# Ten of 32 MLP weight pieces are read from the f32 source for every tile, cast while they are loaded

**Profiler page.** The page is one execution under the profiler, slowest core; times in us unless marked ns, Lnnn a source line. Parts: engine busy times, 40 slices in busy tenths (PEclk is TensorE's granted clock), DMA queues, the critical chain, the costliest instruction groups (busy, mean ns, idle before and its releaser), DMA issues.

```text
span 3388.1 us, 48390 instructions; the slowest of 8 cores (3344.9 to 3388.1 us)
## 1 busy us (share of the span) xinstructions
PE 3175.6 (94%) x15719; PEld 1469.7 (43%) x15719; DVE 1501.0 (44%) x2931; ACT 840.8 (25%) x1253; POOL 833.9 (25%) x787
## 2 busy tenths in 40 slices
PE   4999789889986899999999999999999999999998
PEld 2454344334433344444444444444444444444443
DVE  4544341443666443443445455344656554412123
ACT  1221121231211132330024344103545430110000
POOL 0000000261000134441015566201677750000000
PEclk9999899889998899999999999999999999999999
DMA  9899998689997489997463453636353445543333
GB/s 205 152 162 162 146 154 138 126 135 109 124 160 181 120 191 218 205 212 252 149 221 147 151 192 136 236 149 233 130 187 142 176 161 205 181 161 155 149 149 125
DMA packets 191620, 566.34 MB, mean 167 GB/s; under 512 B 10128, under 2 KB 149520, under 8 KB 162320
## 3 DMA queue, kind: packets, MB, share of 16 engines
q1 hardware_dynamic: 62304, 420.59, 37.2%
q0 software_dynamic: 97008, 96.50, 24.7%
q10 hardware_dynamic: 32064, 46.14, 4.0%
HBM read 613.51 MB, written 121.70 MB: 217 GB/s over the span
## 4 chain that ended last, share of the span: by engine, by line
PE 77%; DMA 11%; DVE 6%; issue 4%; SPq 1%; ACT 1%; DVEq 0%; ACTq 0%; POOL 0%; POOLq 0%
PE ps L951 26%; PE ps L936 23%; PE ps L728 8%; PE ps L742 6%; PE ps L803 4%; PE ps L776 4%; DMA wring<-wb_ff 3%; PE ps L892 3%; PE ps L894 3%; DMA xin<-x_own 2%; DMA MTs<-mst 2%; DMA W<-w_in 1%; DMA wsTf<-wsT 1%; PE ps L789 1%; PE ps L718 1%
## 5 line engine op out<-in xcount | busy, mean ns | idle before, releaser
L936 PE MATMUL ps<-h2T,wring 128*128 128x512 bf16 x4096 | 949.2, 380 | 15.8 <-DMA wring<-wb_ff 11.3
L951 PE MATMUL ps<-wring,aT 128*128 128x512 bf16 x4096 | 929.9, 380 | 4.0 <-DMA wring<-wb_ff 4.0
L1599 POOL TENSOR_TENSOR acc<-acc,Pb 128x512 f32<-128x512 f32 (+3 forms) x608 | 670.9, 1103 | 556.9 <-ACT Pb L1017 294.1
L1234 DVE SCALAR_TENSOR_TENSOR Tb<-ps,Fqb 128x512 f32<-128x512 f32 (+3 forms) x640 | 416.5, 651 | 631.4 <-PE ps L776 528.6
L936 PEld LDWEIGHTS ps<-h2T,wring 128*128 128x128 bf16 x4096 | 400.7, 98 | 498.7 <-issue 28.7
L951 PEld LDWEIGHTS ps<-wring,aT 128*128 128x128 bf16 x4096 | 399.7, 98 | 479.4 <-issue 13.4
L1017 ACT ACTIVATE Pb<-Tb,NEGF 128x512 bf16<-128x512 f32 (+3 forms) x512 | 348.7, 681 | 558.0 <-DVE Tb L1234 499.2
L728 PE MATMUL ps<-hT,W 128*128 128x512 bf16 x2048 | 467.6, 385 | 5.9 <-ACT uT L994 3.5
L742 PE MATMUL ps<-W,hT 128*128 128x512 bf16 x1536 | 359.4, 391 | 19.3 <-DVE kst L1221 13.5
L1489 DVE TENSOR_TENSOR x<-ps,x 128x512 f32<-128x512 f32 x256 | 176.3, 689 | 363.6 <-PE ps L951 362.4
L1462 DVE TENSOR_TENSOR aT<-rtmp 128x512 bf16<-128x512 f32 x256 | 226.4, 885 | 213.6 <-ACT rtmp L1135 213.6
(11 more groups left out here) (132 smaller groups left out, 1563.7 us busy)
## 6 DMA issues: line engine op xcount, KB each, us to landing
wring<-wb_ff SPq DMA_DIRECT2D x128, 2048.0 KB, 9.6
wb_ff<-w_ff POOLq DMA_DIRECT2D x32, 2048.0 KB, 49.2
wring<-wb_out SPq DMA_DIRECT2D x16, 2048.0 KB, 12.5
W<-w_in POOLq DMA_DIRECT2D x10, 2048.0 KB, 36.3
xin<-x_own SPq DMA_DIRECT2D x16, 1024.0 KB, 18.3
x<-x_own SPq DMA_DIRECT2D x4, 4096.0 KB, 16.7
xin<-x_ext SPq DMA_DIRECT2D x14, 1024.0 KB, 11.2
out<-ost ACTq DMA_DIRECT2D x12, 1024.0 KB, 4.8
```

What stands on the lines that cost most here:

```text
L936: ins = e.matmul(ps[n % 2][:], lhsT=slot[:, c, j * 128:(j + 1) * 128], rhs=h2T[:, c, :], start=(c == 0), stop=(c == KC - 1))
L951: ins = e.matmul(ps[6 + n % 2][:], lhsT=aT[fg % 2][:, c, b * 128:(b + 1) * 128], rhs=slot[dg][:, c, 0:512], start=(c == 0), stop=(c == 15))
L1234: e.scalar_tensor_tensor(out=Tb[late(u)][g % NTB][:, 0:N], in0=ps[s_bank[s_no["S", g]]][:, 0:N], scalar=SCALE, in1=Fqb[late(u)][u % 2][:, ...
L1599: e.tensor_tensor(out=sums[:, c0:c0 + N], in0=sums[:, c0:c0 + N], in1=pb, op=ALU.add).then_inc(s_acc, 1)
```

**Starting point.**

| | before |
|---|---|
| median time | 3390.51 us |
| the profiled execution's own time | 3389.88 us |
| its span on the slowest core | 3388.1 us |
| spans of the 8 cores | 3344.9 to 3388.1 us |
| TensorE busy | 3175.6 us (94%) |
| VectorE, ScalarE, GpSimd busy | 1501.0, 840.8, 833.9 us |
| DMA issues for MLP weights | 32 casts (GpSimd), 128 ring loads (SyncE) |

**Reference program.**

```python
D_MODEL, BATCH, SEQ, D_FF = 2048, 4, 4096, 8192     # 8 attention heads and 8 gating heads of 128
def reference(x, norm_mix_g, w_in, b_f, ..., w_out, norm_ffn_g, w_ff1, w_ff2, norm_final_g):
    h = rmsnorm(x, norm_mix_g)
    z = einsum('bsd,de->bse', h, w_in)              # q, k, v, forget gates, zu, zv
    attn = forgetting_attention(q, k, v, log_sigmoid(f + b_f))   # causal
    gm = chunked_spatial_gating(zu, zv, ...)
    merged = concatenate([rmsnorm(attn, ...), rmsnorm(gm, ...)], axis=-1)
    x = x + einsum('bse,ed->bsd', merged, w_out)
    h2 = rmsnorm(x, norm_ffn_g)
    a = relu(einsum('bsd,df->bsf', h2, w_ff1))
    x = x + einsum('bsf,fd->bsd', a * a, w_ff2)
    return rmsnorm(x, norm_final_g)
```

**Change tried.** Ten of the 32 MLP pieces (every third of the cast order from its ninth on) are cast to no scratch. GpSimd loads each of them from the f32 source into its ring slot, cast to bf16 on the way, in each of the four tiles: 40 loads in the queue that does the casts. 26 casts stay, spread wider. GpSimd issues a direct load between two of its additions, at the first step whose MLP group lies past the one that frees the slot, and waits for TensorE there; SyncE passes these pieces over. In the last tile GpSimd has nothing else to do.

```diff
@@ -133,20 +133,24 @@
             cast_order += ["ff1_%d_%d" % (fg + 1, i) for i in range(4)]
         cast_order += ["ff2_%d_%d" % (fg, i) for i in range(4)]
 
+    direct = cast_order[8::3]
+    cast_order = [name for name in cast_order if name not in direct]
+
 
 
 
     ring_order = []
     done = {"op": 0, "f1": 0, "f2": 0}
-    n_slot = [0] * 5
+    n_slot, n_direct = [0] * 5, [0] * 5
     n_ring = [0]
 
     def then_piece(name, by, upto, slot=None):
         if slot is None:
             slot = n_ring[0] % 3
             n_ring[0] += 1
-        n_slot[slot] += 1
-        ring_order.append((name, slot, n_slot[slot], by, upto))
+        loads = n_direct if name in direct else n_slot
+        loads[slot] += 1
+        ring_order.append((name, slot, loads[slot], by, upto))
 
     def pieces_in_turn(names, by):
         for name in names:
@@ -497,6 +501,32 @@
         p, n = 3 * (m - m0) + j, 3 * (m1 - m0)
         return range(n_steps(tt + 1) * p // n, n_steps(tt + 1) * (p + 1) // n)
 
+    def pe_at(by, count):
+
+        tt, i = divmod(count - 1, 16 if by == "op" else 64)
+        if by == "op":
+            return tt - 1, M_ALL + i
+        fg, j = divmod(i, 16)
+        if by == "f1":
+            return tt, j if fg == 0 else 16 + 32 * (fg - 1) + j
+        if fg < NFG - 1:
+            return tt, 32 + 32 * fg + j
+        return tt, M_ALL + (16 if tt + 1 < NCH else 0) + j
+
+    direct_loads = []
+    slot_last = {}
+    for name, slot, n, by, upto in ring_order:
+        if name in direct:
+            direct_loads.append((name, slot) + slot_last[slot])
+        slot_last[slot] = (by, upto)
+
+    step_group = {}
+    for tt in range(NCH - 1):
+        for m in range(M_ALL):
+            for j in range(3):
+                for k in steps_at(tt, m, j):
+                    step_group[tt + 1, k] = m
+
     units_through = {}
     for tt in range(NCH - 1):
         for m in range(M_ALL):
@@ -512,6 +542,7 @@
         s_const, s_gconst = sem("consts"), sem("gmlp_consts")
         s_w = {name: sem("w_" + name) for name in list(w_slot) + ["f"]}
         s_ring = [sem("ring%d" % i) for i in range(5)]
+        s_direct = [sem("direct%d" % i) for i in range(5)]
         s_x = [sem("xin%d" % i) for i in range(4)]
         s_x_of = [s_x[n] if n < 4 else s_x[n % 2] for n in range(4 * NT)]
         s_kst = [sem("kst%d" % i) for i in range(2)]
@@ -590,6 +621,10 @@
             def fill_ring(upto):
                 while ring[0] < min(upto, len(ring_order)):
                     name, slot, n, by, until = ring_order[ring[0]]
+                    ring[0] += 1
+                    if name in direct:
+                        last[slot] = (by, until)
+                        continue
                     e.wait_ge(s_cast[name], 16)
                     if slot in last:
                         e.wait_ge(s_done[last[slot][0]], last[slot][1])
@@ -599,7 +634,6 @@
                         e.wait_ge(s_mm, use_done(*under[slot]))
                     e.dma_start(out=wring[slot][:], in_=pieces[name][0][:]).then_inc(s_ring[slot], 16)
                     last[slot] = (by, until)
-                    ring[0] += 1
 
             def load_unit(u):
                 qi, h, i = u // NH, u % NH, u % 2
@@ -700,7 +734,7 @@
             def piece():
                 name, slot, n, by, until = ring_order[ring[0]]
                 ring[0] += 1
-                e.wait_ge(s_ring[slot], 16 * n)
+                e.wait_ge((s_direct if name in direct else s_ring)[slot], 16 * n)
                 return wring[slot]
 
             def bank_free(n):
@@ -1574,7 +1608,7 @@
             load_w("v0")
             load_w("v1")
             e.dma_start(out=Wf[:], in_=f_src).then_inc(s_w["f"], 16)
-            cast(14, 16, 7)
+            cast(9, 16, 11)
             for name in ("q0", "q1", "u0", "u1"):
                 load_w(name)
 
@@ -1625,16 +1659,27 @@
                 u, n = items[k][0], items[k][1]
                 if n == 6 and u >= 1:
                     unit_out(u - 1)
-                if k in (8, 30, 52):
+                if k in (8, 52):
                     cast_next()
                 if k == 40:
                     load_w("z0")
             unit_out(NH - 1)
             load_w("z1")
-            cast(10, w_after["z1"] + 4, 5)
+            cast(6, w_after["z1"] + 4, 8)
+            n_direct = [0]
+
+            def load_direct(tt, m):
+
+                while n_direct[0] < len(direct_loads) and pe_at(*direct_loads[n_direct[0]][2:]) <= (tt, m):
+                    name, slot, by, count = direct_loads[n_direct[0]]
+                    n_direct[0] += 1
+                    e.wait_ge(s_done[by], count)
+                    e.dma_start(out=wring[slot][:], in_=pieces[name][1]).then_inc(s_direct[slot], 16)
+
             for qi in range(1, NCH):
                 first, n_items = tile_items[qi]
                 for k in range(n_items):
+                    load_direct(qi - 1, step_group[qi, k] - 1)
                     add_P(first + k)
                     u, n = items[first + k][0], items[first + k][1]
                     if n == 6 and u % NH >= 1:
@@ -1642,6 +1687,8 @@
                     if k % 13 == 2 and n_cast[0] < len(cast_order):
                         cast_next()
                 unit_out(qi * NH + NH - 1)
+                load_direct(qi - 1, 2 * M_ALL)
+            load_direct(NCH - 1, 2 * M_ALL)
 
     return nc
 
```

**Effect.** Slower: a run takes 1.5% more time than it did.

The changed kernel is slower: 1.0149 times the kernel before, 95% interval 1.0100 to 1.0199. Two of its four runs and one of the four of before fell in a state in which cores of one die were granted a lower clock; ratio and comparison use the others (3437.74 and 3448.66 us, median 3443.2 us, against 3389.32 to 3399.64 us). The profiled executions are 3437.74 us after (span 3436.2) and 3389.88 us before (span 3388.1).

The account below looks back on a forecast made before the run. The prediction took TensorE to bound the MLP, with scratch costing time only through DMA traffic in the projections. It summed 3390 - 25 (fewer casts) + 20 (late direct loads) = 3385 us, with a range of 3335 to 3490 us.

Parts of the forecast that it names:

- scratch loads as hidden: MLP: TensorE is the limit, busy 495 of 500 us in the first tile, so ring loads cost it no time.
- the casts' price as DMA traffic in the projections: Projections: engines 94% busy, TensorE idle 86 of 600 us; five casts fewer there are 91 us less DMA time.
- 18 to 22 us for a direct load alone: Last tile: a direct load without casts takes this long and fits, at a DMA share of 0.41.
- strongest counter-case: All tiles: direct loads land in 36 us, 6 us past their window; 40 add 240 us less 25, about 3600 us.
- within 2%: Whole kernel: time within 2% of before, chance 0.63, against 0.09 for faster and 0.28 for slower.
- about four of ten to be late by 5 us, 20 us in all: Tile where casts still share the queue, at DMA share 0.77: late direct loads add 20 us.
- the 30 us that the prediction gave a load: MLP: a load has about 30 us until TensorE needs it; a piece of four matmul groups takes 14.8 us.
- The estimate of 25 us for the projections: Projections: fewer casts save about a third of TensorE's 86 us idle time, about 25 us.
- The missing term: Second, third and last tile: the sum held no loss for direct loads there.

**Why the prediction was wrong.**

**The outcome and its main cause.** The kernel got 1.5% slower (interval 1.0 to 2.0%), mainly because in the first of the four tiles the direct loads (GpSimd's loads of a piece from the f32 source) run beside the nine casts that are still made in that tile, in the same queue. There six of the eight direct loads on the slowest core took 34 to 53 us to land, where 16 us is usual with no cast in flight, and TensorE was ready for them 26 to 44 us after their issue (landing less the wait). The tile took 538.5 us instead of 454.2 (medians of the eight cores). With these nine casts left out and all direct loads kept it took 446.4 us; with the casts moved ahead of the tile, 446.0 us. The direct loads are the other half of it: without them in this tile, casts kept, it took 448 to 454 us on four cores, and 481 to 486 us on four where two scratch loads (SyncE's loads from the bf16 scratch) came late.

**What was right.** The prediction took scratch loads as hidden and the casts' price as DMA traffic in the projections: with neither the ten casts nor any direct load the kernel took 3336.5 us, 0.979 of before. In keeping with that, the loads of activations in the projections (`xin<-x_own`) landed in 8.7 us after the change and in 18.3 before; but GpSimd also waited 345.5 us for its own casts before and not at all after (slowest cores), and no run separates the two. It estimated 18 to 22 us for a direct load alone and thought it fits the last tile: it landed in 16.2 us (median there), and waits for it came to 4.4 us on the slowest core. Its strongest counter-case, direct loads past their window in every tile for 3600 us, did not come. The time fell inside its range of 3335 to 3490 us and within 2%, which it held likeliest; but that is two errors of opposite sign, a gain put 46 us too low and losses put 97 us too low, and so in part luck.

**The step that failed.** The prediction foresaw that casts would share the queue in the first tile, and then wrote "about four of ten to be late by 5 us, 20 us in all". Six were late on the slowest core, 11 us each on average, 66.7 us; two scratch loads added 14.3 us, and the same matmuls were 14.7 us longer busy, at a lower clock after the waits. The mechanism was right, its size four times too small (84 us in the medians of the cores). A better number stood in the profile before: a pair of casts landed in 49 us, and a direct load beside a cast is such a pair. 49 less the 30 us that the prediction gave a load is 19 us late, not 5, and 76 us for its four loads; six were late, by less each.

**The mis-sized gain.** The estimate of 25 us for the projections, a third of TensorE's idle time in the first 600 us, was too low: the first MLP matmul starts 71 us earlier. About half of that was won in the 600 us that it looked at: TensorE had then begun 3263 weight loads (median of the cores), a count that the kernel before reached at about 637 us, so some 37 us. The other half came behind them, where five more casts were saved and the sum had nothing; there TensorE's granted clock also rose, from 0.92 to 0.95 on the slowest cores. With 26 casts ahead of the MLP again the start went back to 1127.7 us, 7 us before the old one.

**The missing term.** Nothing was set down for the second and third tile, without a reason, and nothing for the last. They lost 13, 10 and 9 us (601.7, 633.1 and 580.3 us); with no direct loads they took 587.0, 616.3 and 571.3 us. In the second tile a direct load is issued together with the attention's first loads and one scratch load. The DMA view of these 32 us (1756 to 1788) of the changed kernel:

```profile
q1 hardware_dynamic: 1595, 6.87, 62.3%
q0 software_dynamic: 1567, 1.60, 35.7%
...
wring<-w_ff POOLq DMA_DIRECT2D x1, 2048.0 KB, 40.7
```

The engines are full (62.3% and 35.7%), and TensorE waits 15.0 us for the scratch load issued at 1756.5 us, which lands after 30.8 us. The third tile has one such wait, of 18.4 us. In the kernel before, such waits came to 4.2 and 5.2 us in these two tiles, and with no direct loads to none (slowest cores). That the direct loads bring these waits is measured; that this one overlap causes all of a tile's loss was not tested alone.

**The sum.** Predicted -25 and +20, that is -5 us; in the medians of the cores -71, +84 and +32, that is +46 us (the median span of a core grew by 43.9). The gain was estimated about three times too small and the loss of the first tile four times; of the +46 us, 13 are what these two leave and the rest is the term that was left out.

**Open.** Whether a direct load beside a cast is held up by order within the software queue or by its share of full engines was not separated by a run: the runs take the casts away, and with them both. The packets of two loads say that neither alone does it. For the load issued at 1289.8 us, 1.1 us after a cast, the queue had moved 2586 of the 4128 packets of both when the cast landed (1318.8 us): all 2064 of the cast, and so about a quarter of the load's. Most of the load came after the cast, but not all, as strict order would have it. Another was issued at 1227.6 us, just before the cast ahead of it had landed (1197.4 us plus 31.3), and followed by a cast at 1239.7; it took 37.5 us, and of the 2991 packets that the queue moved until it landed some 930 were those of the cast behind it. What makes one core of a pair meet late scratch loads beside casts stays open too.

**What to carry to other kernels.**

A transfer that was done once and out of the way becomes part of a deadline when it is done at each use: price it in the company it will have, not alone. Here a casting load that by itself filled four fifths of the DMA engines and landed in 16 us took 39 us beside a cast of the same size, and TensorE was ready for it after 26 us. Moving the rest of the casts out of the way removed the stalls of that tile, but gave the gain back at the start (0.5% slower than the kernel before), so a change of this kind has to be judged on both stretches at once.

**What the runs showed of the hardware.**

A casting load of 2 MB (written) took 16.5 us by itself, with the software queue on the engines for 80.7% of the 17 us window, while a plain load of a piece of the same size landed in 8.3 us. The Trainium skill (DMA: Bandwidth & Descriptors, Anatomy of one DMA — SWDGE (gpsimd) path) gives a fit for GpSimd's DMAs of 2.0 us plus the bytes at 436 GB/s. For 2,097,152 bytes that is 6.8 us, and for the 4 MB read here 11.6 us, both estimates by that page. The trace differs from both, and the measurement decides.

A wait of 13.37 us cost more than itself: in the 6 us after it TensorE was granted 0.51 of its clock (the 1.2 GHz level), and 16 matmuls filled 5.93 us. At the pace of the next 15 us (69 matmuls at the full clock) they would take about 3.5 us, an estimate.

With no direct loads at all, the eight cores split in two groups in the first tile, 448 and 484 us, by two scratch loads that came late on the slower cores (36 us to land on core 7). In each pair of cores that share a sequence the slower was the one whose MLP began later, by 10 to 15 us. The runs do not show why.
